# Gathered rows ahead of the gates, the tokens split inside the experts' stage, sub-keys turned behind the first query

## The chip, the cores and the metric

One Trainium2 chip, one of its cores. The time is that of one execution on the device, in microseconds; several executions are timed, and their median counts. One further execution is taken with a profile, which gives the rows below.

## The reference

One layer of a hybrid decoder over 16 + 512 prompt tokens and 8 new tokens of 1024 values each, in float32: RWKV-7 time mixing beside differential attention, merged by gates, then PEER, a mixer that picks experts by product keys. The change touches PEER alone:

```python
q = (x @ peer_wq).reshape(N, 8, 2, 128)
s = einsum('nhcd,ckd->nhck', q, peer_subkeys)     # 2 x 128 sub-keys
v1, i1 = top_k(s[:, :, 0], 16); v2, i2 = top_k(s[:, :, 1], 16)
sc, ci = top_k(all sums v1 + v2, 16)              # 16 of 256 pairs
idx = e1 * 128 + e2; gate = softmax(sc)           # 16384 experts
hid = gelu(einsum('td,thkd->thk', x, u_tab[idx])) * gate
out = einsum('thk,thkd->td', hid, v_tab[idx])
```

Each token uses 8 x 16 experts, and each expert is one row of 1024 values in `peer_u` and one in `peer_v`.

## The kernel before

The core's five engines run one program each and meet at semaphores. Stages follow one another, with a barrier between two stages; a stage has its own tiles. After the merge of the branches (`close`) there are four stages of PEER and one that stores.

**Choosing (`pick`, function `peer_choose`).** For each of 8 heads TensorE makes the two queries (8 x 2 products over 128 weight columns each), multiplies them by the turned sub-keys `kT`, and VectorE finds the best 16 of each half, then the best 16 of the pairs. The sub-keys `kr` are loaded first by SyncE, turned by TensorE, copied by ScalarE to `kT`, and only then does the first query start. In SyncE's queue stand the sub-keys, a block of `peer_u`, the two first weight tiles and a second block of `peer_u`. GpSimd adds the pairs (L2068) and looks up the indices (L2076), VectorE compares (L2145). Behind the heads TensorE already multiplies some blocks of `peer_u` with the tokens ("stored" blocks below).

**Spreading (`spread`).** 392 of the 520 tokens, the dense ones (`DT`), get a full matrix of gates, expert by token, which goes to HBM. The other 128 tokens (sparse) use gathered rows.

**Splitting (`split`, `split_columns`).** The dense tokens are split into a high part `xh`, rounded to the format that TensorE takes at full rate, and the rest `xl`; ScalarE copies, VectorE subtracts, tile by tile. TensorE turns the sparse tokens, and ScalarE copies them to `xs`, one token per partition. A barrier follows.

**Experts (`experts`, `peer_experts`).** The dense tokens go through all 16384 experts, in 64 pairs of 2 x 128 experts. For a pair that is not stored: SyncE loads U and V (1 MB each) and the gates M; TensorE turns U in four steps (L2448, tile `pU`, two banks); ScalarE copies the high part `UH` and VectorE subtracts the rest `UL` (L2598, `rest_u`) after each step; TensorE multiplies by the tokens in three products per tile (L2458, tile `pH`, 24 products for each half of the pair); ScalarE applies the gelu; VectorE multiplies by the gates (L2606, `gate`, one for each half e = 0, 1); ScalarE splits off `GH`, GpSimd the rest `GL` (L2565, `rest_g`). V is split too, by ScalarE (L2509) and GpSimd (L2569, `rest_v`, on 128 x 2048). Then eight tiles of six products with V (L2469, tile `pV`, four banks), and VectorE adds each to the sum (L2610, `add`). For a stored pair, every third from the fifth on, the products with U were made in the stages before, and the gelu reads them from HBM.

The order is written out by hand in bodies. Body m holds pair p = m (products with V), q = m + 1 (products with U, gates) and r = m + 2 (turns). TensorE: products of q with U if q is not stored; then for n in 0..7: at even n a turn of r if r is not stored, and the product of p with V. VectorE: the two gates of q, then for each n `rest_u` of r at even n, `add` of p, and its share of the gathered rows. So there are three kinds of bodies among the 62: 20 in which q is stored (r full), 22 in which both q and r are full, and 20 in which q is full and r stored. GpSimd: `rest_v` and two `rest_g` of q, then the gathers.

The sparse tokens: 128 rows of `peer_u` (one per token, slot by slot) are gathered by GpSimd with an indirect DMA (L2575) into ten buffers, and VectorE multiplies each by `xs` and sums it up (L2616); in the second half of the stage 128 rows of `peer_v` are scaled and added to `ys` (L2625). `share` gives a body five parts if its q is full and one if q is stored (one body in the middle has none); that makes 5 or 6 rows per full body in the first half, 6 or 7 in the second, and 1 or 2 in a stored one. A gather waits until VectorE has used the row that lay in its buffer. Four of the ten buffers (`spare`) lie where the tokens before the split lay.

Of the kernel before, what the change touches and what calls it, by code (L numbers as in the profile page):

```python
# [17 lines left out]
ALU = mybir.AluOpType  # L18
# [1815 lines left out]
def split_columns(nc, c, x, hi, lo, xs):  # L1834

    with Stage(nc, "split") as s:
        pt = [s.ps(f"pt{b}", [P, 4, P]) for b in range(2)]
        cut, turned = s.sem("cut"), s.sem("turned")
        blk = s.block()

        @blk.tensor
        def _(pe):
            for b in range(2):
                for q in range(4):
                    last = nc.tensor.transpose(pt[b][:, q, :], x[:, 4 * b + q, DT:TQ], c["ident"][:, :])
                last.then_inc(turned, 1)

        @blk.scalar
        def _(act):
            for k in range(KD):  # L1850
                sc(nc)(hi[:, k, :], x[:, k, 0:DT], ACT.Copy).then_inc(cut, 1)
            for b in range(2):
                act.wait_ge(turned, b + 1)
                sc(nc)(xs[:, b * 512:(b + 1) * 512], pt[b][:, :, :].rearrange("p q d -> p (q d)"), ACT.Copy)

        @blk.vector
        def _(dve):
            for k in range(KD):
                dve.wait_ge(cut, k + 1)
                nc.vector.tensor_tensor(lo[:, k, :], x[:, k, 0:DT], hi[:, k, :].bitcast(F32), ALU.subtract)  # L1860

# [11 lines left out]
def peer_choose(nc, ins, c, xn, eT, rows_of, gate_of, hscr):  # L1875
# [8 lines left out]
    with Stage(nc, "pick") as s:  # L1884
# [40 lines left out]
        def _(sp):  # L1925
# [13 lines left out]

            sp.dma_start(kr[:, :, :], ins["peer_subkeys"][0].rearrange("c k d -> k c d")).then_inc(keys, 16)  # L1940
            table(0)
            for e in range(2):
                weights(0, e)
# [13 lines left out]
        def _(pe):  # L1957
# [37 lines left out]
            pe.wait_ge(keys, 16)  # L1995
            for e in range(2):
                last = nc.tensor.transpose(pS[:, e, :], kr[:, e, :], c["ident"][:, :])
            last.then_inc(kturn, 1)
            pe.wait_ge(kcop, 1)
            for h in range(PH):  # L2000
                query(h, 0)
                query(h, 1)
                score(h)
                for n in blocks(h):
                    if n == 0:
                        turn(0)
                    if n + 1 < PICK_BLOCKS:
                        turn(n + 1)
                    hidden_of(n)
# [8 lines left out]
        def _(act):  # L2018
# [24 lines left out]
            act.wait_ge(kturn, 1)  # L2043
            sc(nc)(kT[:, :, :], pS[:, 0:2, :], ACT.Copy).then_inc(kcop, 1)
            act.sem_inc(copied, 1)
            for h in range(PH):
                query(h, 0)
                query(h, 1)
# [265 lines left out]
def peer_experts(nc, ins, c, xh, xl, mscr, mlast, acc, xs, ys, rows_of, gate_of, spare, hscr):  # L2314
# [11 lines left out]
    with Stage(nc, "experts") as s:  # L2326
# [10 lines left out]
        row = spare + [s.sb(f"row{n}", [P, D])[:, :] for n in range(SLOTS - len(spare))]  # L2337
# [11 lines left out]
        spent, own = s.sem("spent"), s.sem("own")  # L2349

# [100 lines left out]
        def product_u(pe, q):  # L2451
            for e in range(2):
                pe.wait_ge(u_lo, q.ucount(4, 2 * e + 2))
                if q.after(1):
                    pe.wait_ge(gated, q.count(2, e - 1))
# [6 lines left out]
        def product_v(pe, q, n):  # L2462
            if n == 0:
                pe.wait_ge(v_lo, q.count(1, 1))
                pe.wait_ge(g_lo, q.count(2, 2))
            pe.wait_ge(added, q.count(ND, n + 1))
# [6 lines left out]
        def _(pe):  # L2473
            def first():
                for st in range(4):
# [52 lines left out]
        def _(act):  # L2528
# [6 lines left out]
            def first():  # L2535
                for st in range(4):
# [42 lines left out]
        def _(pool):  # L2579
# [5 lines left out]
            for n in range(SLOTS):  # L2585
# [43 lines left out]
        def _(dve):  # L2629
            dve.sem_inc(added, 4)  # L2630
            nc.vector.memset(ys[:, :], 0.0)
            for st in range(4):
                rest_u(dve, Pair(0), st)
            for e in range(2):
# [3 lines left out]
            for m in range(NB):  # L2638
                p, q, r = Pair(m), Pair(m + 1), Pair(m + 2)
                mine = list(range(until(m), until(m + 1)))  # L2640
                for e in range(2):
                    gate(dve, q, e)
# [162 lines left out]
```

## Time and profile before

| what | value |
|---|---|
| median of 3 runs | 2651.5 us (2651.25 to 2652.78) |
| profiled execution: its own time | 2648.13 us |
| its span | 2646.7 us |
| mean granted clock of TensorE | 0.929 |
| TensorE busy | 2354.4 us (89%) |
| VectorE busy | 1700.3 us (64%) |
| GpSimd busy | 910.8 us (34%) |
| ScalarE busy | 772.8 us (29%) |

The profile records the start and duration of each instruction on the engines PE (TensorE), PEld (its weight loads), DVE (VectorE), ACT (ScalarE), POOL (GpSimd) and of the DMA issues of SP (SyncE). An instruction that starts before its operands' path is free shows the waiting as duration; matmuls are pipelined, so that the distance from start to start tells more than one's duration. "Idle before" is the time for which an engine had nothing to do, with the event that ended it.

### The profile page before, as it was taken

Reading aid. Unit: us, or ns where it says so; the run is one execution under the profiler, and the core shown is the slowest. Engines: PE = TensorE matmul, PEld = TensorE weight load, DVE = VectorE, ACT = ScalarE, POOL = GpSimd, SP = SyncE. Lnnn points to the kernel's source line nnn. Section 1 sums busy time; section 2 is a strip of 40 time slices with the busy share of each in tenths; the row PEclk is TensorE's granted clock in tenths of the full one; section 3 lists DMA queues with packets and bytes.
Section 4 is the critical chain, followed back from the end, with each engine's and each line's share of the span. In section 5 each row is a group of like instructions: output and inputs, shape, how many; then the busy total and the mean of one; then the engine's idle time right before and its main releaser. Section 6 shows DMA issues by size and latency. Waiting matters only on the chain. (4 is left out here: it accounts for less than half of the span.)

```text
span 2646.7 us, 44935 instructions
## 1 busy us (share of the span) xinstructions
PE 2354.4 (89%) x16971; PEld 2073.1 (78%) x16971; DVE 1700.3 (64%) x3598; ACT 772.8 (29%) x1303; POOL 910.8 (34%) x651
## 2 busy tenths in 40 slices
PE   2999888888869896999989979999999999999988
PEld 2899777766543596776668759999999999989988
DVE  2662555444567342899669726777776668777775
ACT  1422111122322221112257733333333332323331
POOL 2000000000014000223200036777777767777772
PEclk8999988988568898999989989999999999999999
DMA  2223000211248321222317987777787777787871
GB/s 69 72 85 115 13 3 3 64 49 60 62 142 298 113 85 50 59 79 88 114 53 198 225 315 259 277 256 274 272 270 262 263 260 269 262 298 254 285 244 68
DMA packets 252158, 428.95 MB, mean 162 GB/s; under 512 B 81030, under 2 KB 181825, under 8 KB 237282
## 3 DMA queue, kind: packets, MB, share of 16 engines
q1 hardware_dynamic: 206433, 264.20, 31.3%
q0 software_dynamic: 45568, 162.63, 18.0%
q8 instruction: 103, 1.69, 0.3%
q14 instruction: 54, 0.43, 0.1%
HBM read 383.10 MB, written 43.68 MB: 161 GB/s over the span
## 5 line engine op out<-in xcount | busy, mean ns | idle before, releaser
L2469 PE MATMUL experts_pV<-experts_GH,experts_VH 128*128 128x392 f32 x1024 | 370.0, 361 | 0.7 <-DVE keep_xT L2610 0.7
L2469 PE MATMUL experts_pV<-experts_GH,experts_VL 128*128 128x392 f32 x1024 | 353.3, 345 | 0.0
L2469 PE MATMUL experts_pV<-experts_GL,experts_VH 128*128 128x392 f32 x1024 | 353.0, 345 | 0.0
L2569 POOL TENSOR_TENSOR experts_VL<-experts_V,experts_VH 128x2048 fp32r<-128x2048 f32 x64 | 295.3, 4614 | 116.7 <-ACT experts_VH L2509 116.4
L2610 DVE TENSOR_TENSOR keep_xT<-experts_pV,keep_xT 128x392 f32<-128x392 f32 x512 | 276.7, 555 | 39.9 <-PE experts_pV L2469 39.8
L2458 PE MATMUL experts_pH<-keep_xh,experts_UH 128*128 128x392 f32 x704 | 241.4, 343 | 0.0
L2458 PE MATMUL experts_pH<-keep_xl,experts_UH 128*128 128x392 f32 x704 | 240.0, 341 | 0.0
L2458 PE MATMUL experts_pH<-keep_xh,experts_UL 128*128 128x392 f32 x704 | 239.5, 340 | 0.0
L2606 DVE TENSOR_TENSOR experts_G<-experts_pH,experts_M 128x392 f32<-128x392 f32 x128 | 72.0, 563 | 250.6 <-ACT experts_pH L2519 134.9
L1260 POOL IOTA att_dist<- 128x528 f32 x1 | 0.6, 572 | 633.4 <-POOLq L73 633.4
L2469 PEld LDWEIGHTS experts_pV<-experts_GH,experts_VH 128*128 128x128 f32 x1024 | 196.2, 192 | 5.9 <-DVE keep_xT L2610 4.0
L2469 PEld LDWEIGHTS experts_pV<-experts_GL,experts_VH 128*128 128x128 f32 x1024 | 196.7, 192 | 0.0
L2469 PEld LDWEIGHTS experts_pV<-experts_GH,experts_VL 128*128 128x128 f32 x1024 | 196.3, 192 | 0.0
L2565 POOL TENSOR_TENSOR experts_GL<-experts_G,experts_GH 128x392 fp32r<-128x392 f32 x128 | 175.3, 1393 | 2.8 <-ACT experts_GH L2525 2.8
L2509 ACT ACTIVATE experts_VH<-experts_V 128x2048 fp32r<-128x2048 f32 x64 | 122.4, 1912 | 130.7 <-PE experts_pV L2469 130.7
L2503 ACT ACTIVATE experts_UH<-experts_pU 128x512 fp32r<-128x512 f32 x176 | 104.5, 595 | 186.5 <-PE experts_pU L2448 186.5
L2448 PE MATMUL experts_pU<-keep_ident,experts_U 128*128 128x128 f32 x704 | 110.0, 281 | 53.4 <-DVE experts_UL L2598 45.5
L2448 PEld LDWEIGHTS experts_pU<-keep_ident,experts_U 128*128 128x128 f32 x704 | 88.8, 144 | 66.9 <-DVE experts_UL L2598 52.5
L2519 ACT ACTIVATE experts_pH<-experts_pH 128x392 f32<-128x392 f32 x88 | 42.4, 482 | 314.1 <-PE experts_pH L2458 314.1
L2458 PEld LDWEIGHTS experts_pH<-keep_xh,experts_UL 128*128 128x128 f32 x704 | 132.6, 188 | 0.0
L2458 PEld LDWEIGHTS experts_pH<-keep_xl,experts_UH 128*128 128x128 f32 x704 | 132.4, 188 | 0.0
L2458 PEld LDWEIGHTS experts_pH<-keep_xh,experts_UH 128*128 128x128 f32 x704 | 132.4, 188 | 0.0
(432 smaller groups left out, 5330.8 us busy)
## 6 DMA issues: line engine op xcount, KB each, us to landing
experts_V<-in_peer_v SPq DMA_DIRECT2D x64, 1024.0 KB, 6.7
experts_U<-in_peer_u SPq DMA_DIRECT2D x44, 1024.0 KB, 8.4
scratch_gates<-spread_M SPq DMA_DIRECT2D x3, 7680.0 KB, 35.6
experts_M<-scratch_gates SPq DMA_DIRECT2D x64, 360.0 KB, 3.1
keep_K<-in_cache_k SPq DMA_DIRECT2D x64, 256.0 KB, 3.5
keep_V<-in_cache_v POOLq DMA_DIRECT2D x64, 256.0 KB, 3.9
front_w<-in_w_in SPq DMA_DIRECT2D x30, 512.0 KB, 3.9
pick_U<-in_peer_u SPq DMA_DIRECT2D x24, 512.0 KB, 4.2
```

Source lines behind the costliest of these rows:

```text
L1260: nc.gpsimd.iota(dist[:, :], pattern=[[-1, WM]], base=META + 3 * P, channel_multiplier=1, allow_small_or_imprecise_dtypes=True).then_inc(b ...
L2448: last = nc.tensor.transpose(pU[a][:, k, :], U[q.b][:, e, (4 * a + k) * P:(4 * a + k + 1) * P], c["ident"][:, :])
L2458: last = nc.tensor.matmul(pH[e][:, 0:DT], u[e][:, k, :], x[:, k, :], start=(k == 0 and n == 0), stop=(k == KD - 1 and n == 2))
L2469: last = nc.tensor.matmul(pV[n % 4][:, 0:DT], l, r, start=(t == 0), stop=(t == 5))
L2503: sc(nc)(UH[e][:, 4 * a:4 * a + 4, :], pU[a][:, :, :], ACT.Copy).then_inc(u_hi, 1)
L2509: sc(nc)(VH[q.b][:, :, :], V[q.b][:, :, :], ACT.Copy).then_inc(v_hi, 1)
L2519: sc(nc)(pH[e][:, 0:DT], pH[e][:, 0:DT], ACT.Gelu).then_inc(gelued, 1)
L2565: nc.gpsimd.tensor_tensor(GL[q.b][:, e, :], G[e][:, :], GH[q.b][:, e, :].bitcast(F32), ALU.subtract).then_inc(g_lo, 1)
L2569: nc.gpsimd.tensor_tensor(VL[q.b][:, :, :], V[q.b][:, :, :], VH[q.b][:, :, :].bitcast(F32), ALU.subtract).then_inc(v_lo, 1)
L2606: nc.vector.tensor_tensor(G[e][:, :], pH[e][:, 0:DT], M[q.b][:, e, :], ALU.mult).then_inc(gated, 1)
L2610: nc.vector.tensor_tensor(acc[:, n, 0:DT], pV[n % 4][:, 0:DT], acc[:, n, 0:DT], ALU.add).then_inc(added, 1)
```

## The change

Three edits. In `peer_choose`, the sub-keys' load goes behind the first weights, a block of `peer_u` behind both weights, and the sub-keys are turned between the two queries of the first head. `split_columns` goes away: its instructions become the first of the experts' stage, on the same engines, with the banks of `pV` for the turned tokens, and with waits (`x_hi`, `x_lo`, `x_turned`, `x_rows`) where the barrier was. The buffers are renumbered so that the six new ones are gathered into first, and the four spare ones after the split. In the bodies, if q is not stored, VectorE uses the first half of the body's rows ahead of the first gate and the second half ahead of the second gate; if q is stored, the rows stay between the adds.

```diff
-def split_columns(nc, c, x, hi, lo, xs):
...
+            weights(0, 0)
             sp.dma_start(kr[:, :, :], ins["peer_subkeys"][0].rearrange("c k d -> k c d")).then_inc(keys, 16)
+            weights(0, 1)
             table(0)
-            for e in range(2):
-                weights(0, e)
             table(1)
...
-            pe.wait_ge(keys, 16)
-            for e in range(2):
-                last = nc.tensor.transpose(pS[:, e, :], kr[:, e, :], c["ident"][:, :])
-            last.then_inc(kturn, 1)
-            pe.wait_ge(kcop, 1)
             for h in range(PH):
                 query(h, 0)
+                if h == 0:
+                    pe.wait_ge(keys, 16)
+                    for e in range(2):
+                        last = nc.tensor.transpose(pS[:, e, :], kr[:, e, :], c["ident"][:, :])
+                    last.then_inc(kturn, 1)
                 query(h, 1)
+                if h == 0:
+                    pe.wait_ge(kcop, 1)
                 score(h)
...
-            act.wait_ge(kturn, 1)
-            sc(nc)(kT[:, :, :], pS[:, 0:2, :], ACT.Copy).then_inc(kcop, 1)
             act.sem_inc(copied, 1)
             for h in range(PH):
                 query(h, 0)
+                if h == 0:
+                    act.wait_ge(kturn, 1)
+                    sc(nc)(kT[:, :, :], pS[:, 0:2, :], ACT.Copy).then_inc(kcop, 1)
                 query(h, 1)
...
-        row = spare + [s.sb(f"row{n}", [P, D])[:, :] for n in range(SLOTS - len(spare))]
+        row = [s.sb(f"row{n}", [P, D])[:, :] for n in range(SLOTS - len(spare))] + spare
...
@@ product_u
+                if not q.after(1) and e == 0:
+                    pe.wait_ge(x_lo, KD)
@@ product_v
+            if not q.after(1) and n < 2:
+                pe.wait_ge(x_rows, n + 1)
@@ tensor, first
+                for b in range(2):
+                    for k in range(4):
+                        last = nc.tensor.transpose(pV[b][:, k * P:(k + 1) * P], xn[:, 4 * b + k, DT:TQ], c["ident"][:, :])
+                    last.then_inc(x_turned, 1)
@@ scalar, first
+                for k in range(KD):
+                    sc(nc)(xh[:, k, :], xn[:, k, 0:DT], ACT.Copy).then_inc(x_hi, 1)
+                for b in range(2):
+                    act.wait_ge(x_turned, b + 1)
+                    sc(nc)(xs[:, b * 512:(b + 1) * 512], pV[b][:, :], ACT.Copy).then_inc(x_rows, 1)
@@ gpsimd
-            for n in range(SLOTS):
+            for n in range(SLOTS - len(spare)):
+                gather(pool, n)
+            pool.wait_ge(x_lo, KD)
+            pool.wait_ge(x_rows, 2)
+            for n in range(SLOTS - len(spare), SLOTS):
                 gather(pool, n)
@@ vector
+            for k in range(KD):
+                dve.wait_ge(x_hi, k + 1)
+                nc.vector.tensor_tensor(xl[:, k, :], xn[:, k, 0:DT], xh[:, k, :].bitcast(F32), ALU.subtract).then_inc(x_lo, 1)
             nc.vector.memset(ys[:, :], 0.0)
...
+            dve.wait_ge(x_rows, 2)
             for e in range(2):
                 gate(dve, Pair(0), e)
...
                 for e in range(2):
+                    if not q.early:
+                        for one in mine[e * len(mine) // 2:(e + 1) * len(mine) // 2]:
+                            use_row(dve, one)
                     gate(dve, q, e)
                 for n in range(ND):
                     if n % 2 == 0 and not r.early:
                         rest_u(dve, r, n // 2)
                     add(dve, p, n)
-                    for one in mine[n * len(mine) // ND:(n + 1) * len(mine) // ND]:
-                        use_row(dve, one)
+                    if q.early:
+                        for one in mine[n * len(mine) // ND:(n + 1) * len(mine) // ND]:
+                            use_row(dve, one)
```

## Rows read from the trace of the kernel before

**Rows 1.** Busy time by engine, 100 us of the experts' second half

```profile
2200.00:2300.00 100.00, 94.93 (x533) 92.39 (x532) 76.06 (x101) 30.35 (x45) 73.78 (x44) 0.97 0.80 270
```

**Rows 2.** TensorE's waits, experts' two halves: us, times, longest

```profile
PE experts_pU L2448 <- DVE experts_UL L2598: 15.6, 10, 2.2
...
PE experts_pU L2448 <- DVE experts_UL L2598: 27.3, 9, 7.3
```

**Rows 3.** Page, the gates' group: busy, mean ns, idle before, releaser

```profile
L2606 DVE TENSOR_TENSOR experts_G<-experts_pH,experts_M 128x392 f32<-128x392 f32 x128 | 72.0, 563 | 250.6 <-ACT experts_pH L2519 134.9
```

**Rows 4.** Order in time (start, us), VectorE and TensorE, a stored body

```profile
2219.00 0.68 DVE L2598 TENSOR_TENSOR experts_UL<-experts_pU,experts_UH 128x512 fp32r<-128x512 f32 x1
2222.09 4.62 DVE L2625 SCALAR_TENSOR_TENSOR keep_ys<-experts_row,experts_hid,keep_ys 128x1024 f32<-128x1024 f32 x1
...
2219.74 0.66 PE L2448 MATMUL experts_pU<-keep_ident,experts_U 128*128 128x128 f32 x4 [2.53 <-DVE experts_UL L2598]
```

**Rows 5.** Order in time, VectorE, two full bodies

```profile
2231.65 0.57 DVE L2606 TENSOR_TENSOR experts_G<-experts_pH,experts_M 128x392 f32<-128x392 f32 x1 [0.66 <-issue]
2235.95 0.56 DVE L2606 TENSOR_TENSOR experts_G<-experts_pH,experts_M 128x392 f32<-128x392 f32 x1 [3.73 <-ACT experts_pH L2519]
2236.45 0.69 DVE L2598 TENSOR_TENSOR experts_UL<-experts_pU,experts_UH 128x512 fp32r<-128x512 f32 x1
2255.30 0.57 DVE L2610 TENSOR_TENSOR keep_xT<-experts_pV,keep_xT 128x392 f32<-128x392 f32 x1
```

**Rows 6.** Order in time, TensorE, the same two bodies

```profile
2226.60 0.34 PE L2458 MATMUL experts_pH<-keep_xh,experts_UH 128*128 128x392 f32 x1
...
2240.32 0.49 PE L2448 MATMUL experts_pU<-keep_ident,experts_U 128*128 128x128 f32 x3
...
2245.45 0.34 PE L2458 MATMUL experts_pH<-keep_xh,experts_UH 128*128 128x392 f32 x1
...
2258.30 0.34 PE L2469 MATMUL experts_pV<-experts_GH,experts_VH 128*128 128x392 f32 x1
```

**Rows 7.** Order in time, GpSimd, a stored body and the full one after it

```profile
2219.07 4.59 POOL L2569 TENSOR_TENSOR experts_VL<-experts_V,experts_VH 128x2048 fp32r<-128x2048 f32 x1
2223.59 2.03 POOL L2565 TENSOR_TENSOR experts_GL<-experts_G,experts_GH 128x392 fp32r<-128x392 f32 x2
...
2233.47 4.62 POOL L2569 TENSOR_TENSOR experts_VL<-experts_V,experts_VH 128x2048 fp32r<-128x2048 f32 x1 [1.27 <-ACT experts_VH L2509]
```

**Rows 8.** The rows' line: count, ns (least/median/most), first and last start

```profile
L2616 DVE SCALAR_TENSOR_TENSOR experts_row<-experts_row,keep_xs x76: 1204/1208/2973, 1595.5 to 2100.5; 128x1024 f32<-128x1024 f32 x76
```

**Rows 9.** Order in time, VectorE and GpSimd at the end of choosing

```profile
1300.02 2.89 DVE L2145 TENSOR_TENSOR pick_one<-pick_rf,keep_iota 128x1280 f32<-128x1280 f32 x2
1302.83 3.53 DVE L2148 TENSOR_TENSOR pick_ex<-pick_best 128x640 f32<-128x640 f32 x1
...
1301.59 4.09 POOL L2076 TENSOR_TENSOR pick_one<-pick_one,pick_ixf 128x1280 f32<-128x1280 f32 x1 [14.27 <-DVE pick_one L2145]
```

**Rows 10.** Busy time by engine and granted clock behind TensorE's wait

```profile
2220.78:2224.19 3.41, 3.41 (x13) 3.30 (x12) 3.41 (x4) 0.24 (x1) 3.41 (x2) 0.50 1.00 383
2224.19:2227.60 3.41, 3.41 (x22) 3.41 (x21) 3.41 (x3) 0.60 (x1) 2.06 (x3) 1.00 1.06 381
```

**Rows 11.** Start of choosing: SyncE, TensorE; DMA issues, the weights' landing

```profile
1028.47 1.05 SPq L1929 DMA_DIRECT2D pick_w<-in_peer_wq  x2
...
1034.84 9.69 PE L1982 MATMUL pick_acc<-keep_xn,pick_w 128*128 128x260 f32 x32 [4.48 <-DMA pick_w<-in_peer_wq]
...
pick_w<-in_peer_wq SPq DMA_DIRECT2D x16, 512.0 KB, 4.0
```

**Rows 12.** The split and the first U: TensorE, SyncE, TensorE

```profile
1546.36 1.94 PE L1845 MATMUL split_pt<-keep_ident,keep_xn 128*128 128x128 f32 x8 [9.09 <-PEq L73]
...
1551.18 0.35 SPq L2427 DMA_DIRECT2D experts_U<-in_peer_u  x1
...
1556.16 1.12 PE L2448 MATMUL experts_pU<-keep_ident,experts_U 128*128 128x128 f32 x4 [7.86 <-DMA experts_U<-in_peer_u]
```

More of the change, by code:

```diff
@@ L1831, in _ @@
                                        op0=ALU.mult, op1=ALU.mult)
-def split_columns(nc, c, x, hi, lo, xs):
[L1836 to L1860, printed above, removed]
 WITH_HEAD = [0, 0, 0, 1, 1, 1, 1, 20]
@@ L2311, in _, with peer_experts @@
                 last.then_inc(second, 1)
-def peer_experts(nc, ins, c, xh, xl, mscr, mlast, acc, xs, ys, rows_of, gate_of, spare, hscr):
+def peer_experts(nc, ins, c, xn, xh, xl, mscr, mlast, acc, xs, ys, rows_of, gate_of, spare, hscr):
     NQ = KEYS // 2
@@ L2349, in peer_experts @@
         spent, own = s.sem("spent"), s.sem("own")
+        x_hi, x_lo, x_turned, x_rows = (s.sem(n) for n in ("x_hi", "x_lo", "x_turned", "x_rows"))
         blk = s.block()
@@ L2766, in hybrid_step @@
             xs = b.sb("xs", [P, D])
-            split_columns(nc, c, mixed, xh, xl, xs)
             flat = xn[:, :, :].rearrange("p k t -> p (k t)")
-            peer_experts(nc, ins, c, xh, xl, scr["gates"], mlast, acc, xs, ys, rows_of, gate_of,
+            peer_experts(nc, ins, c, mixed, xh, xl, scr["gates"], mlast, acc, xs, ys, rows_of, gate_of,
                          [flat[:, n * D:(n + 1) * D] for n in range(4)], hscr)
```

## The prediction

> **What bounds the kernel now.** I read the busy windows first, then TensorE's waits, then the order in time of one period of the experts' stage. In the stage's second half TensorE is busy 95 of 100 us and VectorE 76 [rows 1], so TensorE sets the end there, and only what makes it wait, or lowers its clock, can move the time. Its waits have one cause: the transposes of the next U (L2448) stand behind VectorE's cut of the U before (L2598), 15.6 us in the first half and 27.3 in the second [rows 2], 42.9 together, once per period of three pairs. The order in time shows why: VectorE, still at the gathered rows of the body before, reaches that cut at 2219.00, and TensorE starts its turn at 2219.74 after 2.53 us of idling [rows 4]. VectorE has the time elsewhere: it idles 250.6 us ahead of its gates [rows 3], mostly while TensorE multiplies a full pair by U. The move fills this idle time.
>
> TensorE's clock belongs to the same account. Right after the wait at 2219.74 the granted clock stands at 0.50 (1.2 GHz) for 3.41 us and TensorE makes 13 products, where the next 3.41 us at 1.00 hold 22 [rows 10]: 9 of 22 of 3.41 us is 1.4 us. The granted clock drops like this nine times in the stage, once for double the length: 14 us in all. Waits of 2.3 us and more are mostly followed by a drop, those of 1.4 to 1.7 by none.
>
> **The sub-keys.** The first weights of the queries are issued at 1028.47, behind the sub-keys and a block of U, and TensorE starts on them at 1034.84, 6.4 us later; the same transfer takes 4.0 us as a rule [rows 11]. Issued first it gains the two issues that stood ahead of it, about 0.5 us each (1.05 for two [rows 11]), and at most the 2.4 us by which it landed late besides: 1.0 to 3.4; I take 2.5. The two transposes and the copy of the sub-keys then lie beside the wait for the first query's copy. VectorE, which sets the later part of this stage, starts by as much earlier.
>
> **The split of the tokens.** It starts at 1546.36; the experts' first U is issued at 1551.18 and TensorE turns it at 1556.16, 5.0 us later [rows 12]. With one stage the issue moves to about 1546.3, and the transfer hides the split (all of which was done between 1546.36 and 1551.18). Gain 4.8 us, below that nothing if the transfer were late by as much. Four gathers now queue on GpSimd behind the split, but the first row is used over 30 us later.
>
> **The rows.** In a body whose q is full, half of its five to seven rows run ahead of the first gate and half, three or four, between the gates. What was behind them, VectorE's cuts and adds, comes after the second gate as before. The first half costs nothing: VectorE is through with the adds about 0.8 us into the body, two or three rows of 1.21 us [rows 8] end by 4.5, and the gate is due at 5.05 (2226.60 to 2231.65) [rows 5, 6]. So what matters is whether the second half fits between the gates, which start at 5.05 and 9.35 [rows 5]. Three rows need 3.6 us of 3.8, so by VectorE's time alone they fit.
>
> But GpSimd starts the rest of V (L2569) at 6.87 of the body, for 4.62 us [rows 7], in the middle of those rows. A row reads two SBUF operands, and such work and GpSimd's exclude each other: the row at 2222.09 took 4.62 us, not 1.21, because the rest of V had run since 2219.07, and both rests of G (2223.59, 1.02 us each) also went ahead of it [rows 4, 7]. Three rows in the stage come up in the middle of a rest of V, and all three took 4.6 us. Today's rows lie between adds, which read PSUM, so GpSimd finds a gap. No row of the experts' stage shows what GpSimd does against rows back to back; the nearest is the end of the choosing stage. There VectorE issues three operations with two SBUF operands in a row (1300.02 twice, 1302.83) and GpSimd comes up at 1301.59, during the second. The third took 3.53 us and ended at 1306.36, after GpSimd's, which ended at 1305.68 [rows 9]. GpSimd got in between.
>
> So I walk a body with that order. Gate at 5.05, next VectorE instruction 0.50 later (2235.95 to 2236.45) [rows 5], row one 5.55 to 6.76, row two to 7.97, the rest of V 4.62 us to 12.6, the first rest of G 1.02 us to 13.6 (it is ready, the second is not), row three to 14.8; less 0.3 for two hand-overs (the row at 2222.09 ended 1.1 us after GpSimd's last, less than a row takes, so it began before that end): second gate at 14.5, 5.1 us late. Two things wait for it.
>
> In a body whose r is also full (22 of 62 bodies), the cut of U follows 0.50 later and lasts 0.69: done at 15.7. TensorE wants its third turn at 13.72 (2240.32) [rows 5, 6]: 2.0 us late.
>
> In a body whose r is stored (20, one of them without rows), the first add follows at 15.0 for 0.57 us. TensorE's fifth product with V needs that add's bank and is due at 12.85 (2258.30 against 2245.45) [rows 5, 6]: 2.7 us late.
>
> Stored bodies no longer wait, as their gates find no rows in front: -42.9. New waits: 22 x 2.0 + 19 x 2.7 = 95. New drops of the clock: a third of the waits of 2.0 us (7), three quarters of those of 2.7 (14), 21 x 1.4 = 29 against 14 now. Sum: 95 + 29 - 42.9 - 14 - 4.8 - 2.5 = +60 us. The profiled execution took 2648.1 us (span 2646.7, 1.4 us around it) and becomes 2708; the median of the runs is 3.4 above it, so 2711 is predicted.
>
> A rule that speaks against the change: the Trainium skill (SBUF — State Buffer, Who interferes with whom) says that a VectorE instruction with two SBUF inputs and a GpSimd instruction that reads SBUF exclude one another, and that the one issued first has the ports for its whole instruction. The 4.62 us of [rows 4] and the 3.53 us of [rows 9] agree. By that rule the rest of V goes ahead of the third row, 2711; without it nothing would hold the rows, 2587.
>
> **The rivals.**
> 1. The third row goes ahead of the first rest of G. Then the second gate is 1.0 us earlier, the waits are 1.0 and 1.7: 22 + 32 = 54, with two drops for 3, against 64.2 taken away: -7, 2645. For it: GpSimd lets a row in between its two rests of G in many bodies. Against it: three of three rows in the middle of a rest of V waited for all.
> 2. Faster: the rows hold GpSimd off while they follow one another, and the rest of V waits instead. Its place is the seam between rows two and three, at 7.97 of the body; if GpSimd loses there, the second gate comes at 9.4, neither new wait arises and the rest of V, done by 13.9, has until the next body. All 64.2 us are gained: 2587. For it: the three GpSimd operations from 2219.07 went past a waiting row in just this manner [rows 7]. Against it: [rows 9], once.
> 3. VectorE reaches the first gate late, the rest of V starts ahead of two or all three rows, and the second gate moves 1.5 us further: waits 3.5 and 4.2, 157, with 33 drops for 46, less 64.2: +139, 2790. For it: stored bodies with two rows (three of 20). Against it: 0.8 + 3 x 1.21 is under 5.05.
>
> **How the numbers follow.** Forecast 0.52, rival one 0.15, two 0.23, three 0.10. This kernel's measurement tells 0.2% from no change. Rival one is split into 0.10 faster and 0.05 same: faster 0.33, same 0.05, slower 0.62. The range runs from 2587 (half of rival two is below it) to 2765 (a part of rival three above), leaving out about 0.18; the forecast alone, with a third of a microsecond either way in each of 41 bodies, the clock's drops between 10 and 30, and the sub-keys' and the split's bounds, has 2685 to 2740.
>
> **What would show it.** Right: the wait of L2448 behind L2598 is gone from stored bodies and stands in bodies with two full pairs; a new wait of L2469 behind L2610 appears; the second gate starts some 5 us after it could; rows of 5 to 6 us, one per full body; more stretches at half clock. Wrong: rests of V of 6 to 8 us and rows all at 1.2 to 1.3 us (rival two); the first U turned at 1556 still, or the first query at 1034.8, for the two small parts. What would make it wrong most easily is the seam: one hand-over decides 124 us.

## The result, and the profile after

The changed kernel takes 2687.3 us (median of 6 runs, 2682.1 to 2692.4) against 2651.4 us before (6 runs): ratio 1.0147, 95% interval 1.0125 to 1.0168. It is slower by 36 us, where 2711 us (+60) was forecast. The profiled execution took 2692.4 us, its span 2691.0; before it was 2646.7, so the two traces stand 44.3 us apart.

TensorE's waits in the two halves of the experts' stage (us in total, times, longest), which answer to [rows 2]:

```profile
PE experts_pU L2422 <- DVE experts_UL L2589: 17.5, 14, 2.9
PE experts_pV L2447 <- DVE keep_xT L2601: 14.5, 10, 1.5
...
PE experts_pU L2422 <- DVE experts_UL L2589: 33.5, 10, 6.3
PE experts_pV L2447 <- DVE keep_xT L2601: 24.1, 9, 3.9
```

The turn of U (now L2422) waits 51.0 us for VectorE's cut (L2589), and the products with V (L2447), which hardly waited, now wait 38.6 us for the add that frees their bank (L2601). Two of the 24 waits of the turn, 0.6 and 2.1 us, belong to the first two turns of the stage, ahead of the bodies; they are as long before (at 1558.69 and 1572.92), and [rows 2], which add up to 42.9, leave them out. So 51.0 + 38.6 - 2.7 = 86.9 us stand against 42.9, 44.0 more. None of these 41 waits is in a stored body any more; all are in bodies whose q is full.

The groups of the gates, of the first half's rows and of the rest of V (busy, mean ns, idle before), of which the first answers to [rows 3]:

```profile
L2597 DVE TENSOR_TENSOR experts_G<-experts_pH,experts_M 128x392 f32<-128x392 f32 x128 | 71.6, 560 | 87.3 <-issue 60.1 <-ACT experts_pH L2501 27.2
L2607 DVE SCALAR_TENSOR_TENSOR experts_row<-experts_row,keep_xs 128x1024 f32<-128x1024 f32 x78 | 154.6, 2021 | 0.0
...
L2556 POOL TENSOR_TENSOR experts_VL<-experts_V,experts_VH 128x2048 fp32r<-128x2048 f32 x64 | 316.2, 4941 | 172.7 <-ACT experts_VH L2491 172.4
```

The gates' idle time fell from 250.6 to 87.3 us, so the rows did move into it. But they grew: 2.0 us is now the mean of one, where the median was 1.21 before [rows 8]. Both sides pay when they meet: the rest of V has a mean of 4.94 us, where 4.6 was one alone [rows 7].

A body of the second half whose r is stored, VectorE and GpSimd in order of time (start, us; x2 is two rows):

```profile
2274.90 0.57 DVE L2597 TENSOR_TENSOR experts_G<-experts_pH,experts_M 128x392 f32<-128x392 f32 x1 [0.32 <-ACT experts_pH L2501]
2275.38 1.28 DVE L2616 SCALAR_TENSOR_TENSOR keep_ys<-experts_row,experts_hid,keep_ys 128x1024 f32<-128x1024 f32 x1
2276.76 7.63 DVE L2616 SCALAR_TENSOR_TENSOR keep_ys<-keep_xn,experts_hid,keep_ys 128x1024 f32<-128x1024 f32 x2
2284.31 0.55 DVE L2597 TENSOR_TENSOR experts_G<-experts_pH,experts_M 128x392 f32<-128x392 f32 x1
...
2276.71 4.61 POOL L2556 TENSOR_TENSOR experts_VL<-experts_V,experts_VH 128x2048 fp32r<-128x2048 f32 x1 [5.75 <-ACT experts_VH L2491]
2281.27 2.04 POOL L2552 TENSOR_TENSOR experts_GL<-experts_G,experts_GH 128x392 fp32r<-128x392 f32 x1
```

Row two (2276.76) starts 0.05 us behind the rest of V and must wait until it ends; then row two runs, then the first rest of G (2.04 us for work of 1.02), then row three. The second gate starts at 2284.31, 14.46 us behind the body's first product (2269.85), and TensorE's wait follows from it:

```profile
2285.39 0.44 PE L2447 MATMUL experts_pV<-experts_GH,experts_VH 128*128 128x392 f32 x1 [2.53 <-DVE keep_xT L2601]
```

A body of the first half with three rows between its gates looks alike, but for one detail (rows of L2607; their accumulator reads are left out):

```profile
1743.48 0.57 DVE L2597 TENSOR_TENSOR experts_G<-experts_pH,experts_M 128x392 f32<-128x392 f32 x1 [0.86 <-issue]
1743.96 1.22 DVE L2607 SCALAR_TENSOR_TENSOR experts_row<-experts_row,keep_xs 128x1024 f32<-128x1024 f32 x1
...
1745.10 1.22 DVE L2607 SCALAR_TENSOR_TENSOR experts_row<-experts_row,keep_xs 128x1024 f32<-128x1024 f32 x1
...
1746.25 5.62 DVE L2607 SCALAR_TENSOR_TENSOR experts_row<-experts_row,keep_xs 128x1024 f32<-128x1024 f32 x1
...
1751.80 0.55 DVE L2597 TENSOR_TENSOR experts_G<-experts_pH,experts_M 128x392 f32<-128x392 f32 x1
...
1745.29 5.50 POOL L2556 TENSOR_TENSOR experts_VL<-experts_V,experts_VH 128x2048 fp32r<-128x2048 f32 x1 [3.00 <-ACT experts_VH L2491]
1750.75 2.01 POOL L2552 TENSOR_TENSOR experts_GL<-experts_G,experts_GH 128x392 fp32r<-128x392 f32 x1
```

Here row two starts 0.19 us before the rest of V. Now the rest of V waits for row two (5.50 us), row three for the rest of V, and the first rest of G for row three. The order from row two on is row, V, row, G: the gate no longer has a rest of G ahead of it and comes 6.51 us behind the start of the rest of V, not 7.60. The waits of such bodies are about 0.7 us (r full) and 1.5 (r stored), in the second half mostly 2.5 of either kind.

Of the 41 full bodies that have rows, 17 have this second order between the gates (row, row, V, row), all in the first half. 20 have the order of the body before it (row, V, row, G, row): 16 in the second half, and four in the first that have three rows ahead of the first gate; there the turn waits 1.8 us. In the other four bodies the first gate itself is so late that the rest of V starts ahead of all rows between the gates (V, row, G, row, row), and their waits are long: 2.9, 3.2, 6.3 and 4.8 us. One of them opens the second half; the other three stand behind the three stored bodies that have two rows. The one before the longest wait:

```profile
2238.66 5.22 DVE L2616 SCALAR_TENSOR_TENSOR keep_ys<-experts_row,experts_hid,keep_ys 128x1024 f32<-128x1024 f32 x1
...
2256.42 0.55 DVE L2597 TENSOR_TENSOR experts_G<-experts_pH,experts_M 128x392 f32<-128x392 f32 x1
```

The first row of the stored body meets the rest of V and takes 5.22 us. So its second row and the full body's own three come late, the last of them meets the next rest of V, and the first gate starts 14.0 us behind the body's first product (at 2242.42) instead of 5.05.

The split and the sub-keys, TensorE and SyncE, answer to [rows 11, 12]:

```profile
1033.38 9.66 PE L1952 MATMUL pick_acc<-keep_xn,pick_w 128*128 128x260 f32 x32 [15.47 <-DMA pick_w<-in_peer_wq]
1042.88 0.38 PE L1970 MATMUL pick_pS<-keep_ident,pick_kr 128*128 128x128 f32 x2
...
1029.20 0.37 SPq L1899 DMA_DIRECT2D pick_w<-in_peer_wq  x1
...
1544.91 1.94 PE L2455 MATMUL experts_pV<-keep_ident,keep_xn 128*128 128x128 f32 x8 [9.16 <-PEq L73]
1550.54 0.69 PE L2422 MATMUL experts_pU<-keep_ident,experts_U 128*128 128x128 f32 x2 [3.69 <-DMA experts_U<-in_peer_u]
```

From the stage's first issue to the first query it is 4.2 us (1029.20 to 1033.38); before, the first issue (of the sub-keys) was at 1027.53 and the query at 1034.84, 7.3 us: 3.1 gained. From the split's transposes to the first turn of U it is 5.6 us, 9.8 before [rows 12]: 4.2 gained.

### The profile page after: what moved, and what is told of

It reads as the page before. It is cut to its first block and busy times, and to the rows that moved or that the text cites. A ratio compares the mean times of both kernels' runs of the same rounds, so it can differ in the third digit from the quotient of the medians.

```text
span 2691.0 us, 44929 instructions
## 1 busy us (share of the span) xinstructions
PE 2363.1 (88%) x16971; PEld 2077.7 (77%) x16971; DVE 1867.5 (69%) x3598; ACT 768.0 (29%) x1303; POOL 904.8 (34%) x651
## 5 line engine op out<-in xcount | busy, mean ns | idle before, releaser
L2447 PE MATMUL experts_pV<-experts_GH,experts_VH 128*128 128x392 f32 x1024 | 372.5, 364 | 38.6 <-DVE keep_xT L2601 38.6
L2556 POOL TENSOR_TENSOR experts_VL<-experts_V,experts_VH 128x2048 fp32r<-128x2048 f32 x64 | 316.2, 4941 | 172.7 <-ACT experts_VH L2491 172.4
L2447 PE MATMUL experts_pV<-experts_GH,experts_VL 128*128 128x392 f32 x1024 | 354.5, 346 | 0.0
L2447 PE MATMUL experts_pV<-experts_GL,experts_VH 128*128 128x392 f32 x1024 | 354.4, 346 | 0.0
L2601 DVE TENSOR_TENSOR keep_xT<-experts_pV,keep_xT 128x392 f32<-128x392 f32 x512 | 272.1, 556 | 68.6 <-PE experts_pV L2447 66.9
L2447 PEld LDWEIGHTS experts_pV<-experts_GH,experts_VH 128*128 128x128 f32 x1024 | 197.6, 193 | 45.8 <-DVE keep_xT L2601 44.7
L2447 PEld LDWEIGHTS experts_pV<-experts_GL,experts_VH 128*128 128x128 f32 x1024 | 198.1, 193 | 0.0
L2447 PEld LDWEIGHTS experts_pV<-experts_GH,experts_VL 128*128 128x128 f32 x1024 | 197.3, 193 | 0.0
L2616 DVE SCALAR_TENSOR_TENSOR keep_ys<-experts_row,experts_hid,keep_ys 128x1024 f32<-128x1024 f32 x78 | 156.2, 2003 | 5.4
L2422 PE MATMUL experts_pU<-keep_ident,experts_U 128*128 128x128 f32 x704 | 110.1, 281 | 54.7 <-DVE experts_UL L2589 51.0
L2607 DVE SCALAR_TENSOR_TENSOR experts_row<-experts_row,keep_xs 128x1024 f32<-128x1024 f32 x78 | 154.6, 2021 | 0.0
L2422 PEld LDWEIGHTS experts_pU<-keep_ident,experts_U 128*128 128x128 f32 x704 | 88.2, 144 | 68.9 <-DVE experts_UL L2589 58.9
L1952 PE MATMUL pick_acc<-keep_xn,pick_w 128*128 128x260 f32 x512 | 117.9, 389 | 21.5 <-DMA pick_w<-in_peer_wq 15.5
L2507 ACT ACTIVATE experts_GH<-experts_G 128x392 fp32r<-128x392 f32 x128 | 67.1, 525 | 234.3 <-DVE experts_G L2597 226.0
```

What stands on the lines that cost most here:

```text
L1952: last = nc.tensor.matmul(acc[:, a, 0:h2], wt[e][:, k, :], xn[:, k, a * h2:a * h2 + h2], start=(k == 0), stop=(k == KD - 1))
L2422: last = nc.tensor.transpose(pU[a][:, k, :], U[q.b][:, e, (4 * a + k) * P:(4 * a + k + 1) * P], c["ident"][:, :])
L2447: last = nc.tensor.matmul(pV[n % 4][:, 0:DT], l, r, start=(t == 0), stop=(t == 5))
L2507: sc(nc)(GH[q.b][:, e, :], G[e][:, :], ACT.Copy).then_inc(g_hi, 1)
L2556: nc.gpsimd.tensor_tensor(VL[q.b][:, :, :], V[q.b][:, :, :], VH[q.b][:, :, :].bitcast(F32), ALU.subtract).then_inc(v_lo, 1)
L2601: nc.vector.tensor_tensor(acc[:, n, 0:DT], pV[n % 4][:, 0:DT], acc[:, n, 0:DT], ALU.add).then_inc(added, 1)
```

## The experiments

The runs are in three groups: each part by itself, other places for the rows, and the hand-over between a row and GpSimd. Ratios are to the kernel before, run on the same chip; it took 2649.6 to 2652.7 us (medians) on the three chips of the experiments, so that times from different chips compare to about 3 us.

### Each part by itself

**rows_back** is the changed kernel with the rows between the adds, as before:

```diff
                 for e in range(2):
-                    if not q.early:
-                        for one in mine[e * len(mine) // 2:(e + 1) * len(mine) // 2]:
-                            use_row(dve, one)
                     gate(dve, q, e)
...
                     add(dve, p, n)
-                    if q.early:
-                        for one in mine[n * len(mine) // ND:(n + 1) * len(mine) // ND]:
-                            use_row(dve, one)
+                    for one in mine[n * len(mine) // ND:(n + 1) * len(mine) // ND]:
+                        use_row(dve, one)
```

> The changed kernel with the gathered rows back between the adds in every body; the split inside the experts' stage and the later sub-keys stay. Theory (the rows between the gates cost all of the loss, the two other edits gain the 3.1 and 4.2 us by which the first query and the first turn of U started sooner): 7 us under the kernel before, about 2644, between 2639 and 2649, and the waits of the transposes behind the cut of U in the stored bodies are back at about 43 us. Rival (one of the two other edits costs the time, through later gathers or a colder clock): 2670 or more.

2641.6 us, ratio 0.9967 (0.9954 to 0.9980). It lies in its range, and the old wait is back (the 2.7 us of the first two turns are in this figure too):

```profile
PE experts_pU L2422 <- DVE experts_UL L2589: 45.2, 21, 7.3
```

So the moved rows alone cost 2687.3 - 2641.6 = 45.7 us, and the two small parts bring about 9.

**keys_only** and **split_only** are the kernel before with the sub-keys' or the split's edit alone (those parts of the diff, nothing else).

> The kernel before with the edit of the sub-keys alone (first weights issued first, sub-keys turned behind the first query). Theory: the first query starts about 4.2 instead of 7.3 us after SyncE's first issue, and nothing eats that up later: 3 us faster, 2648, ratio 0.9988. Rival (VectorE's chain of the choosing hides it, or it is given back at a later transfer): no difference.

> The kernel before with the split of the tokens moved into the experts' stage alone, rows between the adds as before, sub-keys as before. Theory: the first turn of U comes 5.6 instead of 9.8 us after the start of the split: 4 to 5 us faster, 2647, ratio 0.9983. Rival (the later gathers of the four spare buffers, or transfers that now run beside the split, give it back): no difference.

Both 2647.6 to 2647.7 us over 12 runs: 0.9984 (0.9973 to 0.9996) and 0.9982 (0.9974 to 0.9991), that is 4.2 and 4.8 us, each uncertain by 2 to 3. Both agree with their theories.

### Other places for the rows

**half_ahead** keeps the rows ahead of the first gate and puts those between the gates back between the adds; **one_between** also leaves one row between the gates; **two_ahead** is half_ahead with at most two rows ahead:

```diff
-                for e in range(2):
-                    if not q.early:
-                        for one in mine[e * len(mine) // 2:(e + 1) * len(mine) // 2]:
-                            use_row(dve, one)
-                    gate(dve, q, e)
+                ahead = 0 if q.early else len(mine) // 2      # two_ahead: min(len(mine) // 2, 2)
+                for one in mine[:ahead]:
+                    use_row(dve, one)
+                for e in range(2):
+                    gate(dve, q, e)                           # one_between: one row behind gate 0
+                left = mine[ahead:]
...
-                    if q.early:
-                        for one in mine[n * len(mine) // ND:(n + 1) * len(mine) // ND]:
-                            use_row(dve, one)
+                    for one in left[n * len(left) // ND:(n + 1) * len(left) // ND]:
+                        use_row(dve, one)
```

> The changed kernel with only the first half of a full body's rows ahead of the first gate; the second half goes back between the adds. Theory (only the rows between the two gates meet the rest of V on GpSimd; those ahead of the first gate are free): no wait for the second gate, and the stored bodies' waits mostly go too, since 2 or 3 rows of 1.2 us less stand in front of their gates, which were 1.4 to 2.7 us late: 2644 less 43 of waits less up to 14 of clock, 2585 to 2605. Rival (any row ahead of a gate makes the gates late): 2660 or more.

> The version with half of the rows ahead of the first gate, with one of the remaining two to four rows taken from between the adds to between the gates. Theory (one row, 5.55 to 6.8 us into the body, ends before the rest of V starts at 6.87; only the second and third row meet it): the second gate stays on time, no new wait, and the 7 us of waits left in the version without it shrink: 2580 to 2592. Rival (any row between the gates makes the second gate late): 2610 or more.

> As the run half_ahead, but never more than two rows ahead of the gating. In half_ahead three bodies of the second half had three rows ahead; there the third row starts 0.67 us into the rest of V and takes 5.4 us, and TensorE waits 2.8 to 3.5 us in each, 9.8 us in all; with two rows ahead in other bodies there is no such wait. Theory (the row that is pending at the rest of V makes the wait): the three waits vanish, and with them some of the four half-clock stretches at an estimated 1.5 us each: 2591 - 9.8 - 2 = 2579 us (2576 to 2584). Rival (the rows that are put back between the adds lengthen the turn's waits as before the change): 2588 to 2595 us.

half_ahead takes 2591.0 us, ratio 0.9780 (0.9763 to 0.9796). Over the whole stage little is left of TensorE's waits, and in a body of its first half both gates stand clear of rows:

```profile
PE experts_pU L2422 <- DVE experts_UL L2589: 12.4, 6, 3.4
...
PE experts_pH L2434 <- DVE experts_UL L2589: 1.4, 2, 0.8
...
1837.35 0.56 DVE L2597 TENSOR_TENSOR experts_G<-experts_pH,experts_M 128x392 f32<-128x392 f32 x1 [0.20 <-issue]
1841.65 0.57 DVE L2597 TENSOR_TENSOR experts_G<-experts_pH,experts_M 128x392 f32<-128x392 f32 x1 [3.74 <-ACT experts_pH L2501]
...
1839.16 4.64 POOL L2556 TENSOR_TENSOR experts_VL<-experts_V,experts_VH 128x2048 fp32r<-128x2048 f32 x1 [2.35 <-ACT experts_VH L2491]
```

The rest of V takes 4.64 us and VectorE waits for the gelu, not for GpSimd. So the half of the move that goes ahead of the first gate brings about what rival 2 had for the whole move (2587), and the half between the gates costs 2687.3 - 2591.0 = 96 us. The traces differ by 104.7: 75.8 are TensorE's waits (89.6 against 12.4 + 1.4, both with the first two turns), 6.0 arose before the stage (its first transposes start at 1538.94, not 1544.91), and an estimated 13 the clock (10.2 us of half clock in the stage instead of 41.0, 9 of 22 products lost); 10 are not assigned.

one_between takes 2592.4 us, 0.9771 (0.9757 to 0.9785), 0.4 us above its range: one row between the gates costs nothing that can be told, but the waits that were left did not shrink either (12.1 us in the bodies, 11.1 in half_ahead). In the first half the row is through when the rest of V begins, as its theory had it. In the second half it is not: in eight bodies it meets the rest of V and the second gate comes 12.5 us into the body (row at 2120.05 for 5.35 us, gate at 2125.33), which is still in time for the turn and makes the products with V wait 0.6 us in four of them.

two_ahead takes 2587.3 us, 0.9763 (0.9747 to 0.9780). It missed both ranges: of half_ahead's waits the three of 2.6 to 3.4 us are gone, but nine small ones of 3.8 us in all stand in the stored bodies (2.7 of each figure below are the first two turns), and the wait of the products with U grew from 1.4 to 4.0 us,

```profile
PE experts_pU L2422 <- DVE experts_UL L2589: 6.6, 11, 2.1
PE experts_pH L2434 <- DVE experts_UL L2589: 4.0, 2, 2.0
```

and its interval overlaps half_ahead's: the two can't be told apart. All three beat both kernels.

### The hand-over

**v_last** lets the rest of V follow both rests of G on GpSimd; **v_halves** cuts it into two instructions; the rows stay as in the change:

```diff
 # v_last
-                rest_v(pool, q)
                 rest_g(pool, q, 0)
                 rest_g(pool, q, 1)
+                rest_v(pool, q)
...
 # v_halves, in rest_v
-            nc.gpsimd.tensor_tensor(VL[q.b][:, :, :], ...).then_inc(v_lo, 1)
+            for e in range(2):
+                last = nc.gpsimd.tensor_tensor(VL[q.b][:, e, :], ...)
+            last.then_inc(v_lo, 1)
```

> The changed kernel with GpSimd's rest of V behind its two rests of G instead of ahead of them; VectorE's order is that of the change, rows between the gates too. Theory (it is the 4.6 us of the rest of V that block the last rows): the last rows now meet only the first rest of G of 1.0 us, the second gate comes about 10 to 10.5 us into the body instead of 13.3 to 14.5, neither new wait is left, and the rest of V still ends before the next body's products need it: 2585 to 2610. Rival (the rows' own length, or their landing, makes the second gate late, whatever GpSimd does): 2680 or more.

> The changed kernel with the rest of V as two GpSimd instructions of half the length, one per expert of the pair. Theory A (at the end of an instruction a row that waits goes before GpSimd's next one, as the rows went before the first rest of G in the changed kernel's trace): in the first half of the stage the third row waits 2.3 us instead of 4.4, the second gate comes at about 11 and the waits there (33 us) go; in the second half two rows each wait for one half, and the gate is hardly earlier: about 2645, between 2635 and 2660. Theory B (GpSimd's next instruction goes first when it stands ready, as for three rows in the kernel before): nothing changes, 2680 to 2695.

v_last takes 2608.6 us, 0.9841 (0.9824 to 0.9858): without the rest of V between the gates, the waits behind VectorE shrink to 15.5 us (2.7 of it the first two turns) and 4.9 us, at the price of 7.6 us for a late rest of V. The time lies in its range, though the theory had no wait left:

```profile
PE experts_pU L2422 <- DVE experts_UL L2589: 15.5, 12, 2.5
...
PE experts_pV L2447 <- POOL experts_VL L2556: 7.6, 8, 1.0
PE experts_pV L2447 <- DVE keep_xT L2601: 4.9, 9, 1.8
```

It shows that the rest of V is what the rows collide with. v_halves takes 2649.0 us, 0.9992 (0.9982 to 1.0003), in theory A's range, though the work on both engines is the same. GpSimd and VectorE in a body of its second half:

```profile
2142.56 2.40 POOL L2557 TENSOR_TENSOR experts_VL<-experts_V,experts_VH 128x1024 fp32r<-128x1024 f32 x1 [5.33 <-ACT experts_VH L2491]
2144.93 3.38 POOL L2557 TENSOR_TENSOR experts_VL<-experts_V,experts_VH 128x1024 fp32r<-128x1024 f32 x1
2148.27 2.01 POOL L2552 TENSOR_TENSOR experts_GL<-experts_G,experts_GH 128x392 fp32r<-128x392 f32 x1
...
2142.61 3.43 DVE L2618 SCALAR_TENSOR_TENSOR keep_ys<-keep_xn,experts_hid,keep_ys 128x1024 f32<-128x1024 f32 x1
2146.15 3.24 DVE L2618 SCALAR_TENSOR_TENSOR keep_ys<-experts_row,experts_hid,keep_ys 128x1024 f32<-128x1024 f32 x1
```

Half of V, row two, the other half (3.38 us, 1.0 of it waiting), row three (3.24 us), the first rest of G (2.01, 1.0 of it waiting): the engines take turns, one instruction each. Row three now goes ahead of the first rest of G, as in rival 1, in 37 of the 41 bodies, and the time is 4 us from that rival's 2645. That nearness is chance: the waits are 11.4 us in the first half and 45.6 in the second, where rival 1's terms give 29 and 25.

**wait_first** and **gap_first** ask why the waits are 2.5 us and more in the second half only. In wait_first each row of the first half waits for the row before, as those of the second do; in gap_first a memset of one column stands there too:

```diff
             if n < K:
+                if n:
+                    dve.wait_ge(spent, n)
+                    nc.vector.memset(pad[:, n % 64:n % 64 + 1], 0.0)      # gap_first only
                 nc.vector.scalar_tensor_tensor(out=row[n % SLOTS], ...
```

> The changed kernel, where each row of the stage's first half now also waits for the end of the row before it, as the rows of the second half do. Theory (that wait opens the gap ahead of the second row, so that the rest of V comes in after one row and not after two; then two rows and a rest of G stand behind it instead of one row): the new waits of the first half grow from 33 us (0.8 to 1.9 and 1.6 each) to the 2.7 us per body of the second half, about 59 us: 2687 plus 26, with clock drops up to 36 more: 2705 to 2725. Rival (the halves differ because of the number of rows, or of what DMA does there): 2685 to 2695.

> The changed kernel in which a row of the first half waits for the row before (as in the run wait_first) and a tiny VectorE instruction, a memset of one column, stands between the two. Only the start of the second row is moved, by an estimated 0.05 to 0.2 us. In wait_first row two of a three-row body starts 0.01 us before or with the rest of V, which then takes 5.7 us, and the gate comes 6.7 us behind its start; in the second half row two starts 0.05 us behind it, the rest of V takes 4.6 us, row two 5.6 us, and the gate comes 7.6 us behind. Theory (which of the two starts first decides): row two now starts behind the rest of V in the first half as well, the rest of V takes 4.6 us, the gate comes 7.6 us behind, and the 24 waits of the first half rise from 37.6 us in all to about 24 x 2.7 = 64 us; with some 7 to 10 more drops of the clock at 1.5 us the time is 2696 + 26 + 12 = 2734 us (2718 to 2750). Rival (the start does not decide, something else in the second half lengthens its waits): the waits of the first half stay near 38 us and the time near 2696 us (2692 to 2704).

wait_first takes 2696.3 us, 1.0168 (1.0153 to 1.0182): a miss, 9 us under the theory's range and 1 above the rival's. The distance between rows grew from 1.14 to 1.33 us, but row two still starts no later than the rest of V (VectorE, then GpSimd):

```profile
1742.46 1.23 DVE L2609 SCALAR_TENSOR_TENSOR experts_row<-experts_row,keep_xs 128x1024 f32<-128x1024 f32 x1
...
1742.46 5.68 POOL L2556 TENSOR_TENSOR experts_VL<-experts_V,experts_VH 128x2048 fp32r<-128x2048 f32 x1 [2.81 <-ACT experts_VH L2491]
```

gap_first moves row two by 0.05 us more, behind it:

```profile
1754.74 5.64 DVE L2611 SCALAR_TENSOR_TENSOR experts_row<-experts_row,keep_xs 128x1024 f32<-128x1024 f32 x1
...
1760.52 1.83 DVE L2611 SCALAR_TENSOR_TENSOR experts_row<-experts_row,keep_xs 128x1024 f32<-128x1024 f32 x1
...
1762.29 0.56 DVE L2598 TENSOR_TENSOR experts_G<-experts_pH,experts_M 128x392 f32<-128x392 f32 x1
...
1754.69 4.60 POOL L2557 TENSOR_TENSOR experts_VL<-experts_V,experts_VH 128x2048 fp32r<-128x2048 f32 x1 [2.76 <-ACT experts_VH L2492]
1759.26 2.02 POOL L2553 TENSOR_TENSOR experts_GL<-experts_G,experts_GH 128x392 fp32r<-128x392 f32 x1
```

This is the second half's order, the gate comes 7.60 us behind the start of the rest of V, and the kernel takes 2721.2 us, 1.0265 (1.0248 to 1.0282). The first half's waits rose from 37.6 to 53.8 us (24 waits, the first two turns among them), 16 of the 26 us that were expected, and the half-clock stretches of the stage from 12 to 17; the time lies in the theory's range, near its lower end. Which of the two starts first, by 0.05 us, thus costs 25 us over the first half. The four bodies of the first half with three rows ahead of their first gate say the same without any edit: in the changed kernel their row two starts 0.01 us behind the rest of V, which takes 4.61 us, and the gate comes 14.5 us into the body instead of 13.4.

## Why the prediction was right, and where its sizes were off

**The mechanism: right, but for the order at the seam.** The stored bodies lost their waits (42.9 us), the gates' idle time took the rows, the rest of V came up among the rows, the second gate came 14.5 us behind the body's first product (2284.31 - 2269.85 = 14.46), and the turn's cut and the bank's add behind it were late. half_ahead and v_last each take away the meeting of rows and rest of V, and the loss becomes a gain.

**The new waits: right in sum, in part by luck.** 95 us were forecast, 86.9 are found: 48.3 in 22 waits of the turn, 38.6 in 19 of the products with V. But the first half's 22 waits make 29.3 us, where the forecast's terms give 51, and the second half's 19 make 57.6, where they give 44. The order that was forecast (row, row, V, G, row) came in none of the 41 bodies. Most of the first half has row, row, V, row, G, which is rival 1's order, with smaller waits; most of the second has row, V, row, G, row, another order with the same second gate. In the second half, too, a row was taken at the first half's 1.21 us, where it takes 1.28 and the next one starts 1.38 behind it. And the row that a stored body uses behind its last add was left out of the count ahead of the next first gate. So a full body behind a stored one of the second half has four rows there, one of them left by the stored body:

```profile
2300.74 2.67 DVE L2616 SCALAR_TENSOR_TENSOR keep_ys<-keep_xn,experts_hid,keep_ys 128x1024 f32<-128x1024 f32 x2
2303.51 2.67 DVE L2616 SCALAR_TENSOR_TENSOR keep_ys<-experts_row,experts_hid,keep_ys 128x1024 f32<-128x1024 f32 x2
2306.10 0.56 DVE L2597 TENSOR_TENSOR experts_G<-experts_pH,experts_M 128x392 f32<-128x392 f32 x1
```

The first product is at 2300.05, so this gate is 6.05 us behind it, not 5.05. That is a late first gate as in rival 3, in a mild form, and why the turn waits 2.5 us in such bodies, where 2.0 was forecast.

**The clock: the term that was mis-sized.** 21 drops, 29 us against 14 before, were forecast. The trace of after has 11 half-clock stretches in the stage, one of them double, 41.0 us in all against 34.1 before; by 9 lost products of 22 that is 16.8 against 14.0, 2.8 us more instead of 15. The busy windows with the granted clock (the figure before the last two) behind two waits of the same size, of 2.53 us at 2316.50 and 2.51 us at 2337.35, show that the size does not decide:

```profile
2316.50:2319.91 3.41, 3.41 (x22) 3.32 (x23) 3.41 (x7) 1.04 (x3) 2.92 (x3) 1.00 0.70 178
2338.70:2342.11 3.41, 3.41 (x12) 3.41 (x12) 1.14 (x3) 0.00 (x0) 2.78 (x3) 0.50 0.86 289
```

Behind the first the clock stays at 1.00 (2.4 GHz, 22 products), behind the second it falls to 0.50 (1.2 GHz, 12). What does decide was not tried, so why fewer drops came than were forecast stays open.

**The small parts: right.** 4.8 us for the split stands against 4.2 in the trace and 4.8 in its own run; 2.5 for the sub-keys against 3.1 and 4.2.

**The sum.** With measured terms: 86.9 - 42.9 + 2.8 - 4.2 - 3.1 = 39.5 us. The traces differ by 44.3, of which 1.7 arose before the choosing (its first issue is at 1029.20, not 1027.53); 3.1 us are unassigned. Of the 24 us between forecast and median, the clock makes 12.2 (15 more forecast, 2.8 found), the waits 8.1, and 8.5 is that the profiled execution lies 5.1 us above the median of its runs, where it lay 3.4 below it before; the 1.7 and the 3.1 go the other way.

**The rivals.** Rival 1's order came in the first half only, in 17 of its 22 bodies; v_halves gives it nearly everywhere, at 2649.0. Rival 2 did not come: rows do not hold GpSimd off, they alternate with it. Its time, 2587, is that of half_ahead and two_ahead, which have the gains without the meeting. Rival 3 came in four bodies, three of them behind the stored bodies with two rows that it named: their first gates start 6.4 to 14.0 us into the body, and their waits are 17.3 us in all, where four waits of 2.0 were forecast.

## What to carry to other kernels

Before work is moved into VectorE's idle time, look at what GpSimd does in that time: a stretch that is idle in the engine's own queue is not free if the other engine's work holds it up. An instruction that takes 1.2 us costs 5.6 when it meets one of 4.6 us on GpSimd, and the instruction behind it, here a gate that feeds TensorE, pays. Move only what is through before the long instruction starts (here the half ahead of the first gate: 2591 us instead of 2687), or let the long instruction come later, if its result can wait (2609). Cutting it in two, so that what waits gets in between, helps less: 2649, no better than leaving the rows between the adds (2642).

## What the runs showed of the hardware that was not expected

- Between rows back to back on VectorE and GpSimd's operations the turn changed at each end of an instruction: half of V 2.40, row 3.43, half of V 3.38, row 3.24, rest of G 2.01 us (v_halves). A single row behind a gate also went ahead of the first rest of G (5.35 us at 2120.05, one_between). But in the kernel before, a row that stood behind an add let the rest of V and both rests of G pass (4.62 us, [rows 4]); why the cases differ is open.
- Which instruction starts first was worth a full place in the order: row two 0.00 us or 0.05 us behind the start of the rest of V made that operation take 5.68 or 4.60 us and the second gate 0.9 us earlier or later. It is no general rule: in the kernel before, a row behind an add started 0.42 us ahead of the rest of V (2571.25, 4.53 us), while a gather ran on GpSimd, and still had to let it pass; it led to TensorE's longest wait there, 7.3 us:

```profile
2570.83 6.05 DVE L2625 SCALAR_TENSOR_TENSOR keep_ys<-experts_row,experts_hid,keep_ys 128x1024 f32<-128x1024 f32 x1
```

- Waits of TensorE of 2.5 us were followed by half clock in some cases and not in others, with 11 half-clock stretches to 41 waits in the bodies; one stretch (at 1703.82) followed a wait of 1.8 us.
